# Delta-rule solver: each level works on the left half of every block pair

## What was changed

At each level before the last, the moving operand of A_level X is the left blocks of X only (64 columns in place of 128), packed into half as many columns of PSUM; the copy of Q, the product X Q and the subtraction are half as wide too, and the subtraction writes only the left blocks of X, by a strided pattern. At the last level the half-wide Q is the stationary operand (128 by 64), the product covers 64 rows by 64 columns of each tile, and only that part of X transposed is subtracted. The transposes, the masks of A_level and the projections stay as they are.

```diff
@@ -1518,12 +1518,27 @@
         def group(n, i):
             return ((0, 1), (2, 3) + ((PT,) if n < NL - 1 else ()))[i]
 
+        HP = P // 2
+
+        def left(x, n, t0, t1):
+
+            b, R = 2 ** (n + 1), rows(t0)
+            return x[0:R, t0 * P:(t1 - 1) * P + R].rearrange("p (j c i) -> p j c i", c=2, i=b)[:, :, 0, :]
+
+        def packed(x, n):
+            return x.rearrange("p (j i) -> p j i", i=2 ** (n + 1))
+
+        def half_tile(x, t):
+            return x[0:rows(t), t * HP:t * HP + rows(t) // 2]
+
         def Q_bank(t):
-            return PS[2 + 4 * (t // 2)][:, t % 2 * P:(t % 2 + 1) * P] if t < PT else PS[6][0:DEC, 2 * P:2 * P + DEC]
-
-        def X_bank(i, t):
-            return (PS[3 + t // 2][:, (2 * i + t % 2) * P:(2 * i + t % 2 + 1) * P] if t < PT
-                    else PS[5][0:DEC, i * DEC:(i + 1) * DEC])
+            return PS[2 + 4 * (t // 2)][:, t % 2 * HP:(t % 2 + 1) * HP] if t < PT else PS[6][0:DEC, 2 * P:2 * P + DEC // 2]
+
+        def X_bank(t):
+            return PS[3 + t // 2][:, t % 2 * HP:(t % 2 + 1) * HP] if t < PT else PS[5][0:DEC, 0:DEC // 2]
+
+        def XT_bank(t):
+            return PS[3 + t // 2][:, (2 + t % 2) * P:(3 + t % 2) * P] if t < PT else PS[5][0:DEC, DEC:2 * DEC]
 
 
 
@@ -1702,11 +1717,11 @@
                     if n:
                         pe.wait_ge(*s["X_ready"].done(h, 2 * (n - 1) + i))
                     for t in group(n, i):
-                        last = pe.matmul(Q_bank(t), tiles(ML[:, n % 2, :], t), tiles(X, t), start=True, stop=True)
+                        last = pe.matmul(packed(Q_bank(t), n), tiles(ML[:, n % 2, :], t), left(X, n, t, t + 1), start=True, stop=True)
                     last.then_inc(s["Q_psum"].sem, 1)
                 for i in range(2) if n else ():
                     for t in group(n - 1, i):
-                        last = pe.transpose(X_bank(1, t), tiles(X, t), M.c("ident", rows(t), rows(t)))
+                        last = pe.transpose(XT_bank(t), tiles(X, t), M.c("ident", rows(t), rows(t)))
                     last.then_inc(s["XT_psum"].sem, 1)
                 project(pe, ahead, LEVEL_FILL[2 * n], LEVEL_FILL[2 * n + 1])
                 for i in range(2):
@@ -1715,9 +1730,9 @@
                         pe.wait_ge(*s["XT_copied"].done(h, 2 * (n - 1) + i))
                     for t in group(n, i):
                         if n < NL - 1:
-                            last = pe.matmul(X_bank(0, t), tiles(XT, t), tiles(Q, t), start=True, stop=True)
+                            last = pe.matmul(X_bank(t), tiles(XT, t), half_tile(Q, t), start=True, stop=True)
                         else:
-                            last = pe.matmul(X_bank(1, t), tiles(Q, t), tiles(XT, t), start=True, stop=True)
+                            last = pe.matmul(X_bank(t)[0:HP], half_tile(Q, t), XT[:, t * P + HP:(t + 1) * P], start=True, stop=True)
                     last.then_inc(s["XX_psum"].sem, 1)
                 project(pe, ahead, LEVEL_FILL[2 * n + 1], LEVEL_FILL[2 * n + 2])
             pe.wait_ge(*s["X_ready"].done(h, 2 * NL - 1))
@@ -1787,15 +1802,15 @@
             for n in range(NL):
                 for i in range(2):
                     act.wait_ge(*s["Q_psum"].done(h, 2 * n + i))
-                    last = act.activation(Q[:, 2 * i * P:2 * (i + 1) * P], PS[2 + 4 * i][:, 0:2 * P], ACT.Copy)
+                    last = act.activation(Q[:, 2 * i * HP:2 * (i + 1) * HP], PS[2 + 4 * i][:, 0:P], ACT.Copy)
                     if i and n < NL - 1:
-                        last = act.activation(Q[0:DEC, SEQ:TOK], Q_bank(PT), ACT.Copy)
+                        last = act.activation(half_tile(Q, PT), Q_bank(PT), ACT.Copy)
                     last.then_inc(s["Q_copied"].sem, 1)
                 for i in range(2) if n else ():
                     act.wait_ge(*s["XT_psum"].done(h, 2 * (n - 1) + i))
                     last = act.activation(XT[:, 2 * i * P:2 * (i + 1) * P], PS[3 + i][:, 2 * P:4 * P], ACT.Copy)
                     if i:
-                        last = act.activation(XT[0:DEC, SEQ:TOK], X_bank(1, PT), ACT.Copy)
+                        last = act.activation(XT[0:DEC, SEQ:TOK], XT_bank(PT), ACT.Copy)
                     last.then_inc(s["XT_copied"].sem, 1)
                 if n == 0:
                     high(act, ahead, 3)
@@ -1905,13 +1920,16 @@
                     dve.wait_ge(*s["XX_psum"].done(h, 2 * n + i))
                     if n:
                         dve.wait_ge(*s["X_ready"].done(h, 2 * (n - 1) + i))
-                    k = 0 if n < NL - 1 else 1
-                    at = slice(2 * i * P, 2 * (i + 1) * P)
-                    if k:
+                    if n < NL - 1:
+                        x = left(X, n, 2 * i, 2 * i + 2)
+                        last = dve.tensor_tensor(x, x, packed(PS[3 + i][:, 0:P], n), ALU.subtract)
+                    else:
                         dve.wait_ge(*s["XT_copied"].done(h, 2 * (n - 1) + i))
-                    last = dve.tensor_tensor(XX[:, k, at], XX[:, k, at], PS[3 + i][:, 2 * k * P:2 * (k + 1) * P], ALU.subtract)
+                        x = XT[0:HP, 2 * i * P:2 * (i + 1) * P].rearrange("p (t c) -> p t c", t=2)[:, :, HP:P]
+                        last = dve.tensor_tensor(x, x, PS[3 + i][0:HP, 0:P].rearrange("p (t c) -> p t c", t=2), ALU.subtract)
                     if i and n < NL - 1:
-                        last = dve.tensor_tensor(X[0:DEC, SEQ:TOK], X[0:DEC, SEQ:TOK], X_bank(0, PT), ALU.subtract)
+                        x = left(X, n, PT, T)
+                        last = dve.tensor_tensor(x, x, packed(X_bank(PT), n), ALU.subtract)
                     last.then_inc(s["X_ready"].sem, 1)
             for t in range(T):
                 R, S = rows(t), St[t // PT]
```

## What the kernel has to compute

```python
kb = kc * bc
a_mat = jnp.where(strict, jnp.einsum('nbhtd,nbhsd->nbhts', kb, kc) * gam, 0.0)
eye = jnp.eye(cs, dtype=F32)
rhs = jnp.concatenate([vc * bc, kb * jnp.exp(G)[..., None]], axis=-1)
sol = lax.linalg.triangular_solve(a_mat + eye, rhs, left_side=True, lower=True, unit_diagonal=True)
```

## Baseline

| | |
|---|---|
| time, median of 3 | 1784.87 us |
| profiled execution, own time | 1788.51 us |
| its span in the trace | 1786.7 us |
| mean granted TensorE clock | 0.954 |
| TensorE matmul busy | 1624.6 us (91%) |
| TensorE weight load busy | 1469.1 us (82%) |
| VectorE busy | 976.7 us (55%) |
| ScalarE busy | 623.5 us (35%) |
| GpSimd busy | 237.9 us (13%) |

### Profiler output for the unedited kernel

How to read it: one execution, slowest core, us unless ns; L and a number is a source line. 1 busy time by engine, 2 the same in 40 slices (tenths; PEclk the granted TensorE clock), 3 DMA queues, 4 the chain that set the end, 5 groups by cost and what they waited for, 6 DMA issues and landing times. The chain is left out here.

```text
span 1786.7 us, 32028 instructions
## 1 busy us (share of the span) xinstructions
PE 1624.6 (91%) x11288; PEld 1469.1 (82%) x11288; DVE 976.7 (55%) x2118; ACT 623.5 (35%) x1483; POOL 237.9 (13%) x496
## 2 busy tenths in 40 slices
PE   6999999996999999898889997899999899977798
PEld 2789898986999998898878987888788788766798
DVE  2665555554665665535464554756656656653622
ACT  2523232322222221424443432444444444443421
POOL 1000000000000000001000000223323323322000
PEclk9999999997999999898989998999999999998899
DMA  9435252405143232324231221211111111020223
GB/s 305 123 88 133 62 159 70 112 7 136 54 125 91 80 118 65 81 81 134 75 80 32 76 76 42 62 41 51 40 40 50 40 40 50 5 65 1 74 92 107
DMA packets 195255, 141.06 MB, mean 79 GB/s; under 512 B 18332, under 2 KB 178584, under 8 KB 194916
## 3 DMA queue, kind: packets, MB, share of 16 engines
q1 hardware_dynamic: 177772, 130.36, 25.5%
q10 hardware_dynamic: 17400, 9.60, 1.9%
HBM read 128.78 MB, written 11.15 MB: 78 GB/s over the span
## 5 line engine op out<-in xcount | busy, mean ns | idle before, releaser
L166 PE MATMUL bank<-hT,gdn_w_high 128*128 128x288 f32 x512 | 169.1, 330 | 11.3 <-DVE gdn_w_low L1565 8.2
L168 PE MATMUL bank<-hT,gdn_w_high 128*128 128x288 f32 x512 | 152.0, 297 | 0.0
L167 PE MATMUL bank<-hT,gdn_w_low 128*128 128x288 f32 x512 | 151.9, 297 | 0.0
L166 PE MATMUL bank<-output_w_split,gT_high 128*128 128x256 f32 x512 | 144.7, 283 | 2.9 <-DVE gT_low L2388 2.9
L168 PE MATMUL bank<-output_w_split,gT_high 128*128 128x256 f32 x512 | 144.5, 282 | 0.0
L167 PE MATMUL bank<-output_w_split,gT_low 128*128 128x256 f32 x512 | 143.7, 281 | 0.0
L1963 POOL TENSOR_TENSOR gdn_A_level<-gdn_AT,const 128x128 f32<-128x128 f32 (+1 forms) x232 | 115.4, 529 | 135.8 <-DVE gdn_AT L1877 74.3
L166 PEld LDWEIGHTS bank<-hT,gdn_w_high 128*128 128x128 f32 x512 | 97.3, 190 | 22.9 <-DVE gdn_w_low L1565 8.6
L166 PEld LDWEIGHTS bank<-output_w_split,gT_high 128*128 128x128 f32 x512 | 96.9, 189 | 3.2 <-DVE gT_low L2388 3.1
L167 PEld LDWEIGHTS bank<-hT,gdn_w_low 128*128 128x128 f32 x512 | 97.7, 191 | 0.0
L167 PEld LDWEIGHTS bank<-output_w_split,gT_low 128*128 128x128 f32 x512 | 97.5, 190 | 0.0
(11 more groups left out here) (476 smaller groups left out, 4619.4 us busy)
## 6 DMA issues: line engine op xcount, KB each, us to landing
x<-in_w_in_even SPq DMA_DIRECT2D x72, 512.0 KB, 4.4
x<-in_w_in_odd SPq DMA_DIRECT2D x56, 512.0 KB, 4.2
x<-in_w_ada SPq DMA_DIRECT2D x32, 256.0 KB, 4.4
front_w_ada<-in_w_ada SPq DMA_DIRECT2D x6, 1024.0 KB, 14.3
output_w_raw<-in_w_out_even SPq DMA_DIRECT2D x12, 512.0 KB, 3.5
output_w_raw<-in_w_out_odd SPq DMA_DIRECT2D x12, 512.0 KB, 3.6
gdn_E<-G_rows SPq DMA_DIRECT2D x8, 576.0 KB, 5.1
gT<-in_w_ada SPq DMA_DIRECT2D x16, 256.0 KB, 4.4
```

The lines of the kernel that those rows point to most:

```text
L166: pe.matmul(out, w[0], x[1], start=first, stop=False)
L167: pe.matmul(out, w[1], x[0], start=False, stop=False)
L168: return pe.matmul(out, w[0], x[0], start=False, stop=last)
```

## Expected

TensorE was taken to set the time in the delta-rule phase's steady heads. Savings of 1.5 (matmuls), 1 (copies and subtractions) and 1.5 us (last head), 4 us in all, took 1784.87 to about 1781 us, range 1771 to 1787.

## Timing with the edit

The kernel now needs 5.1% more time.

| | before | after |
|---|---|---|
| time, median of 5 | 1787.53 us (1780.03 to 1788.47) | 1897.58 us (1866.16 to 1902.37) |
| ratio | | 1.0513 (95% interval 1.0475 to 1.0551) |
| profiled execution, span | 1786.7 us | 1864.3 us |
| mean granted TensorE clock | 0.954 | 0.898 |

The change makes the kernel slower by 5%. The five times after were 1866.16, 1885.55, 1897.58, 1897.89 and 1902.37 us; the three longest, over 1.5% above the lowest, count as slow runs, and the ratio is formed from the other two. The profiled one is the lowest, so all that the trace shows is the mild case.

What follows compares the result with a forecast made beforehand.

Steps and rivals of the forecast that it cites:

- A small matmul is paced by its weight load: Solver matmuls: 64 columns save at most 0.004 us an instruction; 704 instructions in eight heads, 0 to 3 us, say 1.5.
- two things put at nothing: Solver: no gain for the 64-row tile, and zero for the 64 last-level instructions with a 64-wide stationary operand.
- Shorter copies and subtractions save about 0.11 us each: Solver evictions on ScalarE and subtractions on VectorE: 0.11 us saved each, little of it on the path, 1 us in all.
- The 0.15 us a head: Q matmuls' wait for VectorE's subtraction, about 1 us a head: shorter copies and subtractions take off 0.15, 1 us in all.
- 0.3 in the forecast: Steady heads: gain from matmuls, 1.5 us in eight heads, and from copies and subtractions, 0.15 us a head.
- The last head gains 1.5 us: Last head, no projections to hide behind: shorter copies and subtractions exposed at five levels, 0.3 us each, 1.5 us.
- The clock stays: Delta-rule phase: the sum of 4 us had no clock term; slower by over 0.5% was given 0.06.
- The rival: Delta-rule phase: fewer columns turn PEclk 9 into 8, a tenth of some 490 us, about 1830 us; slower result 0.06.

## Review

### Why the prediction was wrong

The forecast was 1781 us, within 0.5% of before; 1897.58 us was measured. The main cause is the granted clock of TensorE. With 64 moving columns around a wait of 1.1 to 1.3 us it falls to 0.50 inside the solver, in five of the first seven heads of the trace, for 34 to 41 us each, and such a head takes about 82 us in place of 67.0. With TensorE's matmuls alone put back to 128 columns and everything else of the change kept, the kernel took 1792.03 us beside 1791.25 for the kernel before (ratio 1.0004).

- **A small matmul is paced by its weight load, so half the columns save at most 0.004 us each.** Right in kind; the bound was a little low, and two things put at nothing were not. At full clock eight full instructions took 0.84 us in place of 0.89, 0.006 each. The 64-row tile gained about as much again (a group of ten with two of its instructions took 1.15 in place of 1.24), and the last product, with both operands 64 wide, 0.61 for eight in place of 0.81. The Trainium skill, page "TensorE: Matmul & The Clock Gate", section "LDWEIGHTS (loading the stationary operand)", has the load time go by the number of stationary columns at 1.2 per ns, by which 128 would be 107 ns; the one-column matmuls of the trace before follow at 0.107 us.
- **Shorter copies and subtractions save about 0.11 us each, mostly off the path.** Right on the sizes: 0.277 for 0.385 us and 0.286 for 0.419. The 0.15 us a head that this was to take off the wait for the subtraction did not come: the wait was 8.8 us over seven heads and had been 8.5. A head whose clock stays up takes 65.9 us in place of 67.0, 1.1 us less against 0.3 in the forecast, and the matmuls account for all of it.
- **The last head gains 1.5 us, from five levels at 0.3 each.** Wrong in sign: from its opening to the end the profiled run took 10.7 us more. It has no projections, and its solver ran at 0.50 from about 1687 us to its end. Much the same, 11.5 us, appears in the kernel with two projection steps moved, whose first seven heads kept their clock. With the matmuls put back to 128 columns and the copies and subtractions still short, a level of the last head took 3.80 us at full clock in place of 3.96, so what the shorter copies and subtractions give is 0.16 and not 0.3.
- **The clock stays, with 6% for a fall and 1830 us as its price.** This is the step that failed: the sum had no term for the clock. The rival named the fewer columns rightly, but as a small dip spread over the phase, a digit of 9 to 8, without the wait that it takes, and with too small a chance. Measured, a head whose clock fell lost 15 us, and seven such would lose 105. The trace before had signs of it: TensorE idle for 1.2 us in each head before the second level, and in the last head, around waits of 8.05 and 3.94 us and with no projections, the clock at 0.50 for some 20 us.

The last of these in the trace before: the work behind the longer wait, and the clock of the stretch around it (TensorE alone; window, length, busy us, granted clock, DMA share, GB/s):

```profile
1608.12 1.38 PE L1682 MATMUL bank<-const,gdn_k_norm 128*128 128x128 f32 x5 [8.05 <-DVE gdn_q_norm L1861]
```

```profile
1603.00:1616.00 13.00, 6.48 (x26) 0.50 0.00 1
```

What starts the fall was narrowed down by five runs. Reading the half as contiguous columns did not help (ratio 1.0623), so it is not the access pattern of TensorE. With 128 columns at the first two levels only, around the idle time, the ratio was 1.0032; with 64 at those two only, 1.0211. With VectorE's work reordered so that the idle time stood one level later, the fall came one level later (ratio 1.0283). And with two projection steps moved into the idle time, which left 0.5 us of it a head, and every matmul still narrow, the ratio was 1.0002. So in these heads it takes both, a wait of the 1.1 to 1.3 us seen here and narrow matmuls next to it; either alone, the wait with wide matmuls or the narrow matmuls with the wait filled, leaves the clock up in the solvers of the heads that have projections.

What ends it was seen too. With all six levels narrow the clock stayed down for about 37 us, to the end of the solver; with the last four wide it was back after some 10 us, and the head took 71.3 us (1225.05 to 1296.32) in place of 82.0.

The same page of the Trainium skill, section "What's actually happening", has the clock set by how busy TensorE has been. The two levels agree with the trace. But busy time as the profile counts it does not tell them apart: the clock stood at 0.50 over 30 us in which the windows show TensorE busy without a break.

Open: why two of the first seven heads of the trace kept their clock with the same instructions and the same wait. In the kernel with the contiguous read, profiled at 1900.64 us, the clock fell in all seven. Two more falls at 15 us would take 1866 to 1896 us, so this is the likely difference to the executions at 1898 us, but none of them was profiled. Whether the half-wide copies and subtractions are needed beside narrow matmuls for the fall was not tried.

### What to carry to other kernels

Before making a matmul's moving operand narrower, see in a timeline whether its starts are set by the columns or by the weight load; in the second case nothing is gained, and the array streams less in the same time. Then look for waits beside it and for stretches where the clock is already down, and price a fall by the whole stretch until the next wide work. If the narrow form is wanted, put wide matmuls into the wait: here two moved projection steps took back the 5%. What was left was no gain: 12.0 us won in seven heads and 11.5 lost in the last, which has nothing to fill its waits with.

### What the runs showed of the hardware

- The granted clock fell to half around a wait of only 1.1 to 1.3 us, with TensorE otherwise busy, when the products on both sides had 64 moving columns: 0.7 to 2.1 us after it in the kernel after, and in two heads of the kernel with only the first two levels narrow in its last 0.3 us. With products of 128 columns the same wait did nothing in the solvers of the first seven heads.
- With 64-column products, 128-column transposes and 288-column projections in turn, the clock stayed at 0.50 for 34 to 41 us, without a break in the busy time. It rose 3 us after a 128-column product began in place of the 64-column ones.
- A fp32 product of 64 columns with a full 128x128 stationary operand is hardly shorter than one of 128: 0.105 against 0.111 us an instruction, from start to start in groups of eight. At 0.50 the 64-column one takes 0.200 us (1.60 us for eight).
